# Hybrid layer with differential attention: queries and keys of heads 1 to 3 projected inside the attention

### What is the reference?

```python
hn = rms_norm(x, mix_norm_w[l])                      # x: (1, 1024, 1024)
proj = hn @ w_in[l]                                  # 1024 -> 2560
q, k, v, xr, gr = jnp.split(proj, splits, axis=-1)   # 512 columns each
q = q.reshape(b, s, 4, 2, 64).transpose(0, 2, 3, 1, 4)   # 4 heads, 2 maps of 64
...
def block(qb):                                       # 128 query rows, causal
    sc = jnp.einsum('bhcqd,bhckd->bhcqk', q_blk, k) * scale
    bias = jnp.where(dist >= 0, -slopes[:, None, None] * dist, -jnp.inf)
    prob = jax.nn.softmax(sc + bias[None, :, None], axis=-1)
    att = prob[:, :, 0] - lam * prob[:, :, 1]
    return jnp.einsum('bhqk,bhkd->bhqd', att, v)
...
rnn = rglru_branch(xr, gr, ...)   # conv over 4 tokens, two gates, a = exp(..), scan, * gelu(gr)
x = x + jnp.concatenate([att, rnn], axis=-1) @ w_out[l]
x = x + hier_moe(rms_norm(x, ffn_norm_w[l]), ...)    # top-2 of 32 experts
```

### Which lines change?

The projection stage now makes 10 tiles instead of 16: the eight of the recurrence, in the order of two inputs, two gates, two inputs, two gates, and the queries and keys of head 0. The recurrence of a pair follows directly, with two convolution buffers. The values come next; three early rows of scores start behind the third block of values rather than the second.

The other six tiles (queries and keys of heads 1 to 3) are computed in the attention, in 12 halves of 512 tokens. A half consists of 8 chunks of 3 matmuls. Step 0 does 8 chunks, every later step does 4 behind its row's scores until none are left. All halves go to one PSUM bank, `ps_a`; ScalarE copies it into the high part and VectorE subtracts the rest straight from the bank. The weights come by DMA in blocks of 128 columns into one raw buffer, and are split in the steps of `SPLIT_AT`. Within a step TensorE now multiplies with the values before it turns a row. Row buffers go from four to three, turned rows and outputs from two buffers to one, bias rows from four to two. The output weights are loaded to another place, after the last half.

```diff
@@ project_and_recur
+            sp.wait_ge(w_free, 5)
             for c in range(2):
-                load(2 * HALF + c * 2 * P, c + 9, c)
+                sp.dma_start(w_raw[:, 0, :, c * P:(c + 1) * P], w_cols[:, :, c * HALF:c * HALF + P]).then_inc(w_in[0], 16)
+            for c in (1, 0):
+                load(2 * HALF + c * 2 * P, 7 - c, c)
+            sp.dma_start(ahead_raw, w_cols[:, :, ahead_cols(0)]).then_inc(raw_here, 16)
+            sp.wait_ge(low_here, 1)
+            sp.dma_start(ahead_raw, w_cols[:, :, ahead_cols(1)]).then_inc(raw_here, 16)
...
-            for n in range(3, 9):
+            for n in range(3, 11):
                 tile(n, (n - 1) % 4)
-            with pe.Fori(0, 2) as i:
-                for c in range(4):
-                    tile(i * 4 + (c + 9), c)
-                    if c % 2 == 0:
-                        gates(i * 2 + c // 2)
+                if n % 2 == 1:
+                    gates((n - 3) // 2)
@@ attend
-        prob = sb("prob", [P, 4, 2, SEQ])
-        attT = sb("attT", [P, 2, SEQ])
+        attT = qkvT[:, 6]
...
-        ps_o = [ctx.enter_context(nc.psum_tensor(f"ps_o{n}", [P, HALF], F32)) for n in range(2)]
+        ps_o = ctx.enter_context(nc.psum_tensor("ps_o", [P, HALF], F32))
+        ps_a = ctx.enter_context(nc.psum_tensor("ps_a", [P, HALF], F32))
...
+        def last_of(n):
+
+            if n == 0:
+                return 0
+            return n // 2 if n % 2 == 0 and n // 2 < AHEAD else None
+
+        SPLIT_AT = {0: 1, 4: 2, TT: 3, TT + 4: 4, 2 * TT: 5}
...
+            for f in range(2, AHEAD // 2):
+                sp.wait_ge(low_here, f)
+                sp.dma_start(ahead_raw, w_cols[:, :, ahead_cols(f)]).then_inc(raw_here, 16)
...
+            sp.wait_ge(ahead_done, AHEAD)
+            sp.dma_start(wout_raw[:, :, :], io["w_out"][0].rearrange("(k p) n -> p k n", p=P)).then_inc(persist["wout_in"], 16)
@@ attend, scalar: emit, in this order in a step
                     act.wait_ge(turned, n + 1)
-                    act.wait_ge(pv_done, n + 1)
-                    act.activation(attT[:, e % 2, 0:width[e]], ps_t[:, 0:width[e]], ACT.Copy).then_inc(turned_out, 1)
+                    need(act, pv_done, n)
+                    act.activation(attT[:, 0:width[e]], ps_t[:, 0:width[e]], ACT.Copy).then_inc(turned_out, 1)
...
                     ins.then_inc(exp_done, 1)
+                if f := SPLIT_AT.get(step):
+
+                    act.wait_ge(raw_here, 16 * f + 16)
+                    need(act, ahead_done, 2 * f - 2 if f > 2 else 0)
+                    act.activation(ahead_weight(f)[0], ahead_raw, ACT.Copy).then_inc(high_here, 1)
+                if (g := last_of(step)) is not None:
+
+                    act.wait_ge(ahead_done, g + 1)
+                    need(act, scores_done, g // 4 * TT)
+                    act.activation(ahead_home(g, 0), ps_a[:, :], ACT.Copy).then_inc(ahead_high, 1)
@@ attend, vector: emit
                     for c in range(2):
-                        dve.tensor_tensor_reduce(prob[:, e % 4, c, 0:width[e]], ps_s[c][:, 0:width[e]], b, -(QK ** -0.5),
+                        dve.tensor_tensor_reduce(prob[:, n % 3, c, 0:width[e]], ps_s[c][:, 0:width[e]], b, -(QK ** -0.5),
                                                  3e38, ALU.add, ALU.min, neg_max[:, e, c:c + 1]).then_inc(scores_read, 1)
+                if (g := last_of(step - 1)) is not None:
+
+                    dve.wait_ge(ahead_high, g + 1)
+                    dve.tensor_tensor(ahead_home(g, 1), ps_a[:, :], ahead_home(g, 0).bitcast(F32),
+                                      ALU.subtract).then_inc(ahead_out, 1)
@@ attend, tensor
+            def project_ahead(g, k):
+                high, low = ahead_weight(g // 2)
+                if k == 0:
+                    pe.wait_ge(low_here, g // 2 + 1)
+
+                    need(pe, ahead_out, g)
+                tokens = slice(g % 2 * HALF, (g % 2 + 1) * HALF)
+                mm = split_products(pe, [ps_a[:, :]], high[:, k], low[:, k], [hT_hi[:, k, tokens]], [hT_lo[:, k, tokens]],
+                                    k == 0, k == KT - 1)
+                if k == KT - 1:
+                    mm.then_inc(ahead_done, 1)
+
             def emit(h, s):
                 if behind(h, s, 0):
                     scores(h, s)
+                for _ in range(KT if h == 0 and s == 0 else KT // 2):
+                    if chunks:
+                        project_ahead(*chunks.pop(0))
+                if at := behind(h, s, 3):
...
                 if at := behind(h, s, 2):
```

More of the change, by code:

```diff
@@ L77, with ahead_cols @@
 EARLY = 3
+FIRST_AT = 2
+def ahead_cols(f):
+    at = (f % 2) * HALF + (f // 2 + 1) * P
+    return slice(at, at + P)
 ROW_WIDTH = [(TT - s) * P for s in range(TT)]
@@ L130, in project_and_recur @@
         x_sb = lambda n: qkvT[:, span(n, 1)].rearrange("p o n -> p (o n)")
-        conv_x, r_sb, i_sb, a_sb, t_sb = tmp
+        conv_x = [tmp[0], qkvT[:, 0]]
+        r_sb, i_sb, a_sb, t_sb = tmp[1:]
+        x_tile, gate_tile = [0, 1, 4, 5], [2, 3, 6, 7]
+        home = {**{n: mixT[:, CT + t] for t, n in enumerate(x_tile)}, **{n: mixT[:, t] for t, n in enumerate(gate_tile)},
+                8: qkvT[:, 4], 9: qkvT[:, 5]}
         rows_in = sem("rows_in")
@@ L201, in _ @@
             for c in range(2):
[L202 to L205, removed]
+                load((3 + c) * HALF + 2 * P, c + 3, c)
+            sp.wait_ge(w_free, 5)
             for c in range(2):
-                load(2 * HALF + c * 2 * P, c + 9, c)
+                sp.dma_start(w_raw[:, 0, :, c * P:(c + 1) * P], w_cols[:, :, c * HALF:c * HALF + P]).then_inc(w_in[0], 16)
[4 more added lines that the diff above has]
+            sp.dma_start(ahead_raw, w_cols[:, :, ahead_cols(1)]).then_inc(raw_here, 16)
         @block.gpsimd
@@ L296, in _ @@
             act.activation(soft[:, 2, :], soft[:, 1, :], ACT.Exp, scale=-1.0).then_inc(exp_ready, 1)
[L297 to L301, removed]
-                for c in range(4):
[L303 to L318, removed]
+            act.wait_ge(soft_ready, 1)
+            for tile in range(10):
+                if 0 < tile < 9:
+                    split_high((tile + 1, 64 if tile == 7 else 16 * ((tile + 1) // 4 + 1)), (tile + 1) % 4)
+                if tile == 9:
+                    act.wait_ge(conv_ready, CT)
+                    for half, side in V_PIECES:
+                        act.wait_ge(w_in[side], 16 * (5 - 2 * side))
+                        act.activation(wv_hi[:, side, half], w_raw[:, side, half], ACT.Copy).then_inc(w_hi_ready, 1)
+                if tile > 2 and tile % 2 == 1:
+                    gates(tile // 2 - 1)
+                evacuate(tile, home[tile], tile % 4)
             for j in range(TT):
-                act.wait_ge(proj_done, j + 19)
+                act.wait_ge(proj_done, j + 13)
                 act.activation(v_nat[:, j], ps[j % 2][:, (j // 2) % 2], ACT.Copy).then_inc(proj_out, 1)
@@ L369, in convolve @@
             def convolve(t):
[L370 to L371 removed]
+                dve.wait_ge(proj_out, x_tile[t] + 3)
+                into = conv_x[t % 2]
+                link(dve.tensor_scalar(into, mixT[:, CT + t], chan[:, t + 12:t + 13], chan[:, t + 16:t + 17],
                                        ALU.mult, ALU.add))
                 for back in (1, 2, 3):
[L374 to L377, removed]
+                    at = t + 4 * (3 - back)
+                    link(dve.scalar_tensor_tensor(out=into[:, back:], in0=mixT[:, CT + t, 0:SEQ - back], scalar=chan[:, at:at + 1],
+                                                  in1=into[:, back:], op0=ALU.mult, op1=ALU.add))
                 dve.sem_inc(conv_ready, 1)
@@ L426, in _ @@
             dve.tensor_scalar(soft[:, 7, :], soft[:, 5, :], -8.0, None, ALU.mult).then_inc(soft_ready, 1)
-            for tile in range(2, 9):
+            for tile in range(2, 10):
                 split_low(tile + 1, tile % 4)
[L429 to L440, removed]
-                    if c % 2 == 0:
[L442 to L446, removed]
+                if tile == 3:
+                    convolve(0)
+                elif tile % 2 == 0 and tile > 2:
+                    convolve(tile // 2 - 1)
+                    recur(tile // 2 - 2)
+            for n, (half, side) in enumerate(V_PIECES):
+                dve.wait_ge(w_hi_ready, 11 + n)
+                dve.tensor_tensor(wv_lo[:, side, half], w_raw[:, side, half], wv_hi[:, side, half].bitcast(F32),
+                                  ALU.subtract).then_inc(w_lo_ready, 1)
+            recur(CT - 1)
+            dve.wait_ge(proj_out, 12)
             for n, parts in enumerate((q_parts, k_parts)):
                 dve.wait_ge(hi_out, TT + 1 + n)
-                dve.tensor_tensor(parts[:, 0, 1], qkvT[:, 4 * n], parts[:, 0, 0].bitcast(F32),
+                dve.tensor_tensor(parts[:, 0, 1], qkvT[:, 4 + n], parts[:, 0, 0].bitcast(F32),
                                   ALU.subtract).then_inc(first_split, 1)
@@ L527, in gates @@
```

(105 more changed lines are left out.)

90 lines of the change are left out of this document (44 added, 46 removed).

### What does the profiler show before the change?

How to read it: one execution, slowest core, us unless ns; L and a number is a source line. 1 busy time by engine, 2 the same in 40 slices (tenths; PEclk the granted TensorE clock), 3 DMA queues, 4 the chain that set the end, 5 groups by cost and what they waited for, 6 DMA issues and landing times.

```text
span 1112.9 us, 15704 instructions
## 1 busy us (share of the span) xinstructions
PE 1055.9 (95%) x5257; PEld 866.3 (78%) x5257; DVE 861.1 (77%) x1238; ACT 724.7 (65%) x956; POOL 135.9 (12%) x158
## 2 busy tenths in 40 slices
PE   3999999999888899999999999999999999999995
PEld 2888777777667688888888888888888888888872
DVE  5411266661998877768999999999999999999996
ACT  6312366652887622235887888888788888878863
POOL 1000000011000100002151211112121111212010
PEclk8999999999999899999999999999999999999998
DMA  7121111100040374466989999999999999999798
GB/s 244 54 76 39 38 38 38 38 1 1 2 154 1 100 266 152 152 241 272 395 349 409 406 390 380 390 377 386 386 379 387 378 387 382 393 383 376 287 387 313
DMA packets 58793, 273.32 MB, mean 246 GB/s; under 512 B 13088, under 2 KB 23488, under 8 KB 38272
## 3 DMA queue, kind: packets, MB, share of 16 engines
q1 hardware_dynamic: 49264, 255.20, 59.7%
q0 software_dynamic: 9344, 17.06, 4.1%
q10 hardware_dynamic: 144, 0.52, 0.1%
HBM read 255.97 MB, written 33.55 MB: 260 GB/s over the span
## 4 chain that ended last, share of the span: by engine, by line
PE 60%; DVE 4%; DMA 1%; ACT 1%; issue 0%; SPq 0%; DVEq 0%; POOLq 0%; ACTq 0%
PE ps_moe L69 18%; PE ps_moe L71 18%; PE ps_moe L73 18%; PE ps_moe L1495 2%; PE ps_moe L1540 1%; PE ps_moe L1278 1%; DVE w_lo L1460 1%; DVE qkvT L2002 1%; DVE wout_lo L1062 1%; PE ps_moe L1268 1%; DMA y_second<-y_d 0%; DMA y_d<-y_sb,entries 0%; PE ps_moe L1291 0%; PE ps_moe L1261 0%; PE ps_moe L1982 0%
## 5 line engine op out<-in xcount | busy, mean ns | idle before, releaser
L1460 DVE TENSOR_TENSOR w_lo<-qkvT,w_hi 128x1024 fp32r<-128x1024 f32 x192 | 223.9, 1225 | 3.0 <-ACT w_hi L1456 0.6
L1456 ACT ACTIVATE w_hi<-qkvT 128x1024 fp32r<-128x1024 f32 x192 | 192.5, 1057 | 13.3 <-PE ps_moe L73 13.3
L69 PE MATMUL ps_moe<-w_hi,x_hi 128*128 128x512 f32 x520 | 163.6, 396 | 1.2 <-DVE x_lo L1513 1.1
L71 PE MATMUL ps_moe<-w_lo,x_hi 128*128 128x512 f32 x520 | 160.9, 391 | 0.0
L73 PE MATMUL ps_moe<-w_hi,x_lo 128*128 128x512 f32 x520 | 160.4, 390 | 0.0
L1460 DVE TENSOR_TENSOR w_lo<-gate_up,w_hi 128x1024 fp32r<-128x1024 f32 x128 | 148.2, 1226 | 2.1 <-ACT w_hi L1456 0.4
L1456 ACT ACTIVATE w_hi<-gate_up 128x1024 fp32r<-128x1024 f32 x128 | 126.5, 1056 | 4.9 <-PE ps_moe L73 4.9
L73 PEld LDWEIGHTS ps_moe<-w_hi,x_lo 128*128 128x128 f32 x520 | 97.6, 188 | 21.1
L71 PEld LDWEIGHTS ps_moe<-w_lo,x_hi 128*128 128x128 f32 x520 | 97.6, 188 | 21.0
L69 PEld LDWEIGHTS ps_moe<-w_hi,x_hi 128*128 128x128 f32 x520 | 95.1, 188 | 19.5 <-DVE x_lo L1513 1.3
L69 PE MATMUL ps_proj<-hT_hi,k_parts 128*128 128x512 f32 x256 | 84.4, 401 | 1.6 <-DVE hT_lo L356 1.6
(11 more groups left out here) (269 smaller groups left out, 1838.2 us busy)
## 6 DMA issues: line engine op xcount, KB each, us to landing
qkvT<-in_w_exp_gate SPq DMA_DIRECT2D x32, 1024.0 KB, 8.6
qkvT<-in_w_exp_up SPq DMA_DIRECT2D x32, 1024.0 KB, 15.4
gate_up<-in_w_exp_gate SPq DMA_DIRECT2D x32, 1024.0 KB, 8.7
gate_up<-in_w_exp_up SPq DMA_DIRECT2D x32, 1024.0 KB, 15.4
qkvT<-in_w_exp_down SPq DMA_DIRECT2D x16, 2048.0 KB, 15.4
down<-in_w_exp_down SPq DMA_DIRECT2D x16, 2048.0 KB, 15.4
w_raw<-in_w_in SPq DMA_DIRECT2D x10, 1024.0 KB, 5.2
hn_d<-qkvT SPq DMA_DIRECT2D x16, 512.0 KB, 3.7
```

What stands on the lines that cost most here:

```text
L69: nc_mm(o, lh, rh[h], start=start, stop=False)
L71: nc_mm(o, lh, rl[h], start=False, stop=False)
L1456: act.activation(two(w_hi, r), raw_unit(u, par), ACT.Copy).then_inc(q.split_high, 1)
L1460: dve.tensor_tensor(two(w_lo, r), raw_unit(u, par), two(w_hi, r).bitcast(F32), ALU.subtract).then_inc(q.split_low, 1)
```

### How long did it take before?

| what | before |
| --- | --- |
| median of 3 runs | 1115.19 us |
| profiled execution, its own time | 1112.93 us |
| profiled execution, span | 1112.9 us |
| mean granted TensorE clock | 0.982 |
| TensorE busy (matmul) | 1055.9 us, 95% |
| VectorE busy | 861.1 us, 77% |
| ScalarE busy | 724.7 us, 65% |
| GpSimd busy | 135.9 us, 12% |
| HBM traffic | 255.97 MB read, 33.55 MB written |

### Faster or slower?

The kernel now needs 4.9% more time.

The changed kernel took 1169.06 us (median of 4 runs) against 1115.47 us for the kernel before beside it: 4.9% slower, ratio 1.0487 (95% interval 1.0468 to 1.0505).

The account below looks back on a forecast made before the run. The prediction took the projection as bound by TensorE, which idles in the attention. It summed 1115 - 11 + 35 + 1.5 + 3 to about 1143 us, said 1140 us since pieces of the wait may overlap, range 1118 to 1156.

Parts of the forecast that it names:

- The work moved is neutral: Six projected tiles, 288 matmuls, move from the projection into heads 0 to 2 of the attention; TensorE's work stays the same in number.
- About 11 us of idle time is filled: In the attention's heads 0 to 2, the moved matmuls fill TensorE's idle time: about 11 us won.
- A wait of about 3.2 us in each of eleven odd steps: In the attention, TensorE waits for the projected halves' one PSUM bank until ScalarE has copied and VectorE subtracted: 35 us added.
- some 5 us: Chain from a step's end until the bank is free, in steps with a weight split; scores cover 0.6 to 1.6 us.
- The clock costs some 3 us: In the attention, where work is now bound by TensorE, a clock of 0.92 adds some 3 us.
- The single buffers cost 1.5 us in the last head: In the unfilled last head, single buffers of the turned rows and of the output add about 1.5 us.
- The strongest way to the other side: Bank emptied while the scores still run, wait 0.5 us a step, kernel 1109 us; faster by over 0.5% given 0.13.

### Why was the prediction right in its direction and wrong in its size?

The forecast was 1140 us with a range of 1118 to 1156; the kernel took 1169.06 us. The direction and the mechanism held. The main cause of the slowdown is the single PSUM bank of the projected halves, which ScalarE copies only behind a turned row and two exponentials and VectorE subtracts only behind its reductions: TensorE stood still before it for 42.2 us in all, and the standing still lowered its clock, which cost another 17.9 us. Shown by the run in which both engines empty the bank first, with nothing else changed: 1120.39 us, 48.7 us less, and only 3.5 us above the kernel before (1116.86 us beside it).

The sum with what was measured, for the profiled executions: the projection ended 66.8 us earlier. The attention took 119.7 us more: 66.6 us are TensorE's busy time for the moved products (busy 151.9 us in the run with the bank emptied first, 85.3 us before), 35.2 us are more idle time (55.0 against 19.7), and 17.9 us are the same 972 instructions busy for 169.8 instead of 151.9 us at the lower clock. The rest of the kernel took 1.6 us more. Together 54.5 us, the difference of the spans 1167.4 and 1112.9. The terms of the forecast add up to 28.5 us. Of the 26 us between, the clock is 14.9, the waits for the bank 7.2, the single buffers 2.1 and the rest 1.8.

- **The work moved is neutral.** Held within 2 us: 66.8 us gone from the projection and 66.6 us come into the attention; in the run with the bank emptied first 65.0 us were gone.
- **About 11 us of idle time is filled.** In the kernel as it was built it held: up to the row at which the moved products end, idle time other than before the bank went from 11.7 to 1.1 us (182.15 less 138.85, less 42.2). But part of that only hid behind the new wait. With the bank emptied first the same steps idled for 9.1 us, so that 2.5 us were won.
- **A wait of about 3.2 us in each of eleven odd steps (a step is one row of scores), 35 us.** Right in kind, too small: 42.2 us in eleven waits. The first was 1.5 us and six were 2.4 to 3.1 us, a little under the forecast, but the four in steps behind a weight split (ScalarE and VectorE making the two parts of the next weights) were 5.7 to 6.5 us. The forecast had a chain of "some 5 us" for these, less what the scores cover, about 4 us, yet it counted 3.2 us for all eleven, and it left out that VectorE's own split of the weights, 1.23 us, stands there before the scaling, the reductions and the subtraction, so that all of ScalarE's and all of VectorE's pieces come one after the other. With the splits one step later no wait was over 2.9 us, and the kernel took 1158.05 us.
- **The clock costs some 3 us.** This is the step that failed. It was sized from a single stretch of the kernel before, with 5.1 us of idle in 20 and a clock of 0.92; the waits of the new kernel come in every second step, and the clock was 0.88 over all 225 us. It cost 17.9 us, six times the term, and with that in its place the forecast of 1140 us would have been 1155. Besides, that cost falls fully on the time only in a stage that TensorE bounds. In the attention before, VectorE was busy for 88.2 of 105.1 us; in the filled steps of the new one TensorE is the bound and every slow product counts. With idle products in the waits, on top of the later splits, the clock went from 0.93 to 1.00 and the time from 1158.05 to 1145.07 us. The Trainium skill, "TensorE: Matmul & The Clock Gate", section "A second HAM failure mode: psum-queue depth-cycling", tells of a kernel that cycles through PSUM banks, in which small pauses between groups of matmuls make the clock swing between its two levels; the trace, with one bank here, agrees, with starts 0.23 us apart before a wait and 0.43 us behind it (2.4 and 1.2 GHz).
- **The single buffers cost 1.5 us in the last head.** Too small: behind the row at which the moved products end TensorE idled for 11.7 us (42.60 less 30.94) instead of 8.1, 3.6 us more, of which the waits for the one output bank make 3.5. In the run with the bank emptied first these waits sum to 8.4 us over the whole attention, since the wait for the bank of the projected halves no longer hides those of the steps with the moved products.
- **The strongest way to the other side**, the bank emptied under the scores with 0.5 us of wait a step, 1109 us. It did not happen with this order of instructions. With the order changed the waits did vanish, and even then the kernel took 1120.39 us and not 1109. What was won in the filled steps was given back behind them: up to the row at which the moved products end TensorE was idle for 11.7 us before (67.76 less 56.10) and for 9.1 us with the moved products and the emptied bank (132.71 less 123.58), 2.5 us won; behind that row for 8.1 us before (37.30 less 29.22) and for 11.9 us then (40.25 less 28.31), 3.9 us lost, with 4.2 us of waits for the single output bank that the kernel before does not have. That the output bank's single buffer is the reason is argued from the waits: no run gave it a second bank, and the order of TensorE's products within a step had changed too. This accounts for a part only of what stays above the kernel before. The two profiled spans lie 6.0 us apart (1118.9 and 1112.9), and 3.1 of these fall behind the attention (742.65 against 739.6 us), which the change leaves alone but for where and when the output weights are loaded; the profiled execution before was the fastest of its four. No run settles where the 3.5 us of the medians come from.

### What carries over to other kernels?

TensorE's work moved under another stage can win at most the time in which TensorE idles there, here 19.7 us, and it brings its own buffers to empty: before moving it, write down the order in which the emptying engines come to them, with every piece that stands ahead, also those in rare steps. Where an engine waits for a bank, put its emptying at the front of the emptying engines' work; moving the copy and the subtraction there was worth 48.7 us here. And where a change turns a stage over to TensorE, price its clock for the whole stage: here pauses of 2.4 to 2.9 us in every second step left it at 0.93, and filling them brought it to 1.00.

### What did the runs show of the hardware that had not been expected?

The clock falls with pauses that are each short. With waits for the bank of at most 2.9 us, the attention's mean clock was 0.93; filled with products that did nothing, it was 1.00, and the kernel was 13.0 us faster for doing more. Adding useless work made the kernel faster because TensorE bounds the steps with the moved products: beside the waits for the bank it idled there for 1.1 us of 182 in the kernel after. The busy time itself is inflated by the low clock: the same products kept TensorE busy for 169.8 us at a mean clock of 0.88 and for 151.9 us at 0.98. So the stretch of 20 us with a clock of 0.76, which looks three quarters full with 15.11 us of busy time, holds less work than that.
